# Four feed-forward stages: evictions of a pair ahead of its weight splits and conditioning step on VectorE

### Which function is being tuned?

```python
D_MODEL, SEQ, D_FF, FFN_HALF = 1024, 512, 2816, 0.5
def rmsnorm(x, g):
    xf = x.astype(jnp.float32)
    y = xf * lax.rsqrt(jnp.mean(xf * xf, axis=-1, keepdims=True) + NORM_EPS)
    return (y * g.astype(jnp.float32)).astype(x.dtype)
def swiglu(x, w_in, w_out):
    gate, up = jnp.split(x @ w_in, 2, axis=-1)
    return (jax.nn.silu(gate) * up) @ w_out
def macaron_layer(x, mixer, ...):        # two layers: four feed-forward stages
    x = x + FFN_HALF * rmsnorm(swiglu(rmsnorm(x, ffn1_pre_g), ffn1_w_in, ffn1_w_out), ffn1_post_g)
    x = x + rmsnorm(mixer(rmsnorm(x, mix_pre_g)), mix_post_g)
    x = x + FFN_HALF * rmsnorm(swiglu(rmsnorm(x, ffn2_pre_g), ffn2_w_in, ffn2_w_out), ffn2_post_g)
    return x
...
    cond = jax.nn.silu(c)
    for l in range(DEPTH):
        mod = cond @ w_ada[l] + b_ada[l]
        sh1, sc1, g1, sh2, sc2, g2 = [m[:, None, :] for m in jnp.split(mod, 6, axis=-1)]
```

### What does the change do?

In `ffn` of VectorE the call of `halve_to` moves from ahead of the two evictions of the pair to behind them, in all four feed-forward stages. ScalarE's half of the splits stays where it is.

```diff
             def ffn(s):
                 for m in range(NF):
-                    halve_to(ahead_of(s, 2 * m + 1))
                     g, u = scr["g", s, m], scr["u", s, m]
                     w.wait_ge(("proj", s, 2 * m), ("rs", s), *scr.before("g", s, m))
                     e.tensor_tensor(g, ps["proj", s, 2 * m][:], RS[:], ALU.mult).then_inc(
                         dve_done.did(("gate", s, m)))
                     w.wait_ge(("proj", s, 2 * m + 1), *scr.before("u", s, m))
                     e.tensor_tensor(u, ps["proj", s, 2 * m + 1][:], RS[:], ALU.mult).then_inc(
                         dve_done.did(("up", s, m)))
+                    halve_to(ahead_of(s, 2 * m + 1))
                     w.wait_ge(("silu", s, m), ("up", s, m))
                     e.tensor_tensor(g, g, u, ALU.mult).then_inc(dve_done.did(("prod", s, m)))
```

### What does the profiler show before the change?

One profiled execution on the slowest core, in us unless ns is written; L12 is line 12 of the kernel. 1 busy time (PEld: TensorE's weight loads), 2 busy tenths in 40 slices (PEclk: granted clock), 3 DMA queues, 4 the chain that ended last, 5 costly groups with the idle time before them and its releaser, 6 DMA issues.

```text
span 3431.9 us, 43947 instructions
## 1 busy us (share of the span) xinstructions
PE 3349.1 (98%) x18588; PEld 2701.2 (79%) x18588; DVE 1980.5 (58%) x2869; ACT 1354.4 (39%) x2048; POOL 30.2 (1%) x68
## 2 busy tenths in 40 slices
PE   8999999999999999999999999999999999999998
PEld 6888868788888888886688888757888877578887
DVE  6554687675546653435464435586665365766644
ACT  4332466443324332326443323364443233644433
POOL 0000003000000000000000000000000000000000
PEclk9999999999999999999999999999999999999999
DMA  5444330244443433230122334101322241023231
GB/s 191 146 147 145 127 117 3 89 134 147 146 143 117 161 109 99 89 99 31 38 93 98 99 98 147 56 32 57 103 98 98 80 147 62 14 80 98 94 103 56
DMA packets 93076, 342.28 MB, mean 100 GB/s; under 512 B 10320, under 2 KB 10832, under 8 KB 92368
## 3 DMA queue, kind: packets, MB, share of 16 engines
q1 hardware_dynamic: 92880, 339.48, 30.3%
HBM read 337.34 MB, written 2.10 MB: 99 GB/s over the span
## 4 chain that ended last, share of the span: by engine, by line
PE 86%; DVE 7%; ACT 5%; issue 1%; POOL 0%; DMA 0%; SPq 0%; DVEq 0%; ACTq 0%; POOLq 0%
PE ps L806 21%; PE ps L808 20%; PE ps L807 20%; PE ps L874 3%; PE ps L875 3%; PE ps L878 2%; PE ps L921 1%; PE ps L923 1%; PE ps L922 1%; ACT WK L2069 1%; DVE SPL L2175 1%; PE ps L1296 1%; PE ps L897 1%; PE ps L898 1%; PE ps L899 1%; ACT SPH L1541 1%
## 5 line engine op out<-in xcount | busy, mean ns | idle before, releaser
L2175 DVE TENSOR_TENSOR SPL<-RAW,SPH 128x1024 fp32r<-128x1024 f32 x522 | 635.8, 1224 | 933.2 <-ACT SPH L1541 933.1
L1541 ACT ACTIVATE SPH<-RAW 128x1024 fp32r<-128x1024 f32 x522 | 547.9, 1056 | 976.6 <-PE ps L808 869.8
L806 PE MATMUL ps<-HH,SPH 128*128 128x512 f32 x2328 | 920.2, 395 | 9.2 <-DVE SCR L2294 4.6
L808 PE MATMUL ps<-HH,SPL 128*128 128x512 f32 x2328 | 908.6, 390 | 0.0
L807 PE MATMUL ps<-HL,SPH 128*128 128x512 f32 x2328 | 908.6, 390 | 0.0
L806 PEld LDWEIGHTS ps<-HH,SPH 128*128 128x128 f32 x2328 | 438.1, 188 | 113.5 <-issue 11.1
L807 PEld LDWEIGHTS ps<-HL,SPH 128*128 128x128 f32 x2328 | 438.1, 188 | 94.0 <-issue 4.3
L808 PEld LDWEIGHTS ps<-HH,SPL 128*128 128x128 f32 x2328 | 438.0, 188 | 91.4
L806 PE MATMUL ps<-AH,SPH 128*128 128x512 f32 x996 | 389.4, 391 | 2.7 <-DVE AH L2524 2.7
L808 PE MATMUL ps<-AH,SPL 128*128 128x512 f32 x996 | 388.0, 390 | 0.0
L807 PE MATMUL ps<-AL,SPH 128*128 128x512 f32 x924 | 360.0, 390 | 0.0
(11 more groups left out here) (559 smaller groups left out, 4219.4 us busy)
## 6 DMA issues: line engine op xcount, KB each, us to landing
RAW<-in_ws SPq DMA_DIRECT2D x522, 512.0 KB, 3.3
RAW<-in_wa SPq DMA_DIRECT2D x96, 512.0 KB, 3.5
WK<-in_sm SPq DMA_DIRECT2D x2, 2784.0 KB, 10.6
WK<-in_cst SPq DMA_DIRECT2D x2, 1664.0 KB, 7.1
X<-in_x SPq DMA_DIRECT2D x8, 256.0 KB, 8.3
out<-X SPq DMA_DIRECT2D x8, 256.0 KB, 2.1
WK<-in_sm SPq DMA_DIRECT2D x1, 768.0 KB, 4.8
PCT<-in_pc SPq DMA_DIRECT2D x1, 349.0 KB, 2.9
```

The source lines that it names most:

```text
L806: e.matmul(out, wh, rhs[0], start=start, stop=False)
L808: mm = e.matmul(out, wl, rhs[0], start=False, stop=stop)
L1541: e.activation(SPH[:, q:q + 1024], RAW[:, r:r + 1024], ACT.Copy).then_inc(hi_ready.did(("hi", n)))
L2175: e.tensor_tensor(SPL[:, q:q + 1024], RAW[:, r:r + 1024], SPH[:, q:q + 1024].bitcast(F32), ALU.subtract).then_inc(lo_ready.did(("lo", n)))
```

### How long did it take before?

| | |
|---|---|
| median of 3 runs (lowest to highest) | 3439.57 us (3435.62 to 3443.04) |
| the profiled execution: its time, its span | 3433.62 us, 3431.9 us |
| TensorE busy, share of the span | 3349.1 us, 98% |
| VectorE busy, share of the span | 1980.5 us, 58% |
| ScalarE busy, share of the span | 1354.4 us, 39% |
| granted TensorE clock, share of full | 0.993 |
| TensorE (L806) waited for the eviction of a gate tile (L2294) | 4.6 us in all, 3 times, longest 2.4 us |
| TensorE (L788) waited for ADS (L2162) | 4.0 us in all, 3 times, longest 2.4 us |

### What did the forecast say?

TensorE, busy for 98% of the span, was taken as the bound. Waits at six chunks 28 us, plus 4.4 at the first stage's start, less 2 for evictions: about +30 us, 3470 us, range 3461 to 3479 us.

### Faster or slower?

Slower: a run takes 1.2% more time than it did.

The changed kernel takes 3478.22 us (median of 4 runs, 3476.33 to 3487.42); the kernel before, with one more run beside it, 3438.11 us (3435.62 to 3443.04). The ratio is 1.0120, 95% interval 1.0099 to 1.0142: 1.2% slower, 41 us. The forecast was 3470 us, 30 us slower.

What follows compares the result with a forecast made beforehand.

Steps and rivals of the forecast that it cites:

- The main cause: Last conditioning step of a batch: moved behind the eviction ending chunk c - 1, it makes TensorE wait for ADS at chunk c.
- The length of the waits: TensorE's wait for ADS at chunks 14, 30, 110, 126, 174, 190: 4.7 us each, 28 us for six batches.
- what a wait costs: TensorE at the six chunks: each 4.7 us wait counted as 4.7 us of time, 28 us in the sum.
- The start of the first stage: Chunk 6 needs both evictions, a conditioning step and a split: begins about 53.1 us, chunk 7 about 58.6, plus 4.4 us.
- The evictions given back: Other first evictions that TensorE waited for, outside the start of the first stage: give back about 2 us.
- the splits themselves stay in time: VectorE's weight splits: the next two chunks are already split by the pair's end, and a chunk takes about 5.5 us.

### Why the prediction had the cause right and its size too small

The forecast was 30 us slower, and it was 41. Its range ended at 3479 us, 39 us above the 3439.57 us that it started from. The cause was named; one cost was missing.

**The main cause.** The conditioning step that ends a batch makes ADS, which TensorE takes at the start of a chunk before it may go on. VectorE runs in order, and the change puts this step behind an eviction that can only start when the chunk before has ended. So TensorE waits for eviction, multiply-add, transpose and reduction. In the trace, six waits of 4.6 to 4.7 us appear, where the kernel before had one of 1.2 us at these chunks. With the order changed in those six pairs alone the kernel took 3474.33 us against 3434.95, 39 us slower; with it changed in the 82 others 3436.14 us, no difference.

**The length of the waits: right.** They were forecast as 4.7 us, from the durations 0.68, 1.28, 1.25 and 1.22 us and 0.3 us of signals, at six chunks, 28 us. Measured: 27.7 us. The 1.2 us that TensorE had waited at one of them before were not taken off.

**The step that failed: what a wait costs.** The sum took a wait of 4.7 us as 4.7 us of time, and put the slower matmuls behind it at nothing. It left out that the granted clock falls: behind the first wait it was 0.50 (1.2 GHz) for about 6 us of work, and the matmuls, 0.23 us apart at the upper level, came 0.43 us apart. Read from the distances between the places that take ADS, the slow matmuls behind the six waits cost 2.8, 1.5, 2.5, 2.9, 2.5 and 1.3 us, 13.5 us in all. A wait thus costs 4.6 us of idle time and on average 2.3 us of slow matmuls, 6.9 us. The experiment agrees: with the six waits filled by matmuls that fed nothing, so that TensorE was busy until ADS came, the clock behind the first was 1.00, its mean over the second and third feed-forward stages was 1.00 (0.98 and 0.99 unfilled), and the kernel took 1.0078 of the time before instead of 1.0120. The first three feed-forward stages took 387.9, 379.3 and 377.1 us with the change and 382.4, 373.8 and 373.1 us with the waits filled, 15.0 us less, of which 13.8 us lie behind the first of the filled waits.

The Trainium skill, page "TensorE: Matmul & The Clock Gate", section "What's actually happening", says that a gate lets through the full clock or half of it by how busy the array has been, with 1.2 GHz as the idle level. This trace agrees: 1.00 and 0.50 are the levels seen, and the fall is gone when the idle time is filled. The same page's section "HAM oscillation — how this bites in real kernels" describes a kernel whose repeated waits each lead to slow work behind them. This trace agrees here too: slow matmuls follow each of the six waits, 1.3 to 2.9 us of loss.

**The start of the first stage: right in its wait, short in its total.** The split of chunk 6 now waits for RS, two evictions and a conditioning step. Chunk 6 was forecast to begin at about 53.1 us (the terms given for it, 49.0 + 1.4 + 1.3 + 1.2, make 52.9) and began at 52.48 us, after a wait of 6.47 us. Chunk 7 was forecast 4.4 us later than before, at 58.6 us, and came 7.1 us later, at 60.94 us. This is the same step again: 4.1 us are the longer wait, and the other 3 us are slow matmuls behind it. With the order changed in the 82 pairs that end no batch, the same start made the stage only 5.7 us longer: the wait was as long, but the clock was back at 1.00 from 56 us on, where the changed kernel had slow matmuls until 58.6 us.

**The evictions given back: about right.** Forecast were 2 us from evictions that TensorE no longer waits for. With seven pairs left in the old order and 81 changed, the second and third feed-forward stages were 1.4 and 2.0 us shorter than before, 3.4 us, of which 0.6 us is a shorter wait for ADS. That leaves 2.8 us.

**That the splits themselves stay in time: right.** In the fourth feed-forward stage, which has no conditioning steps, all 22 pairs are changed, and the span from its start to the end grew by 0.4 us in 1679. The kernel with 81 pairs changed was not slower but 5 us faster (3429.95 against 3434.95 us).

**The sum, with what was measured:** 27.7 us of waits at six chunks, less 1.2 us that were there before, 13.5 us of slow matmuls behind them, 7.1 us at the start, less the 2.8 us of evictions: 44.3 us. The three stages together grew by 44.4 us in the profiled executions. The medians differ by 40 us, or 41 us by the ratio. The difference from 44 us is one of executions: the profiled one of the kernel before took 3433.62 us, 4.5 us under its median.

**Open.** Six equal waits cost between 1.3 and 2.9 us of slow matmuls, and no run tells what sets the amount. Even one and the same wait can come with or without the fall: behind 2.38 us at the start of the first stage the clock stayed at 1.00 in the kernel before and fell to 0.50 in the one with only the six pairs changed, which lost 1.7 us there. So single traces leave an uncertainty of a few us. The kernel with 81 pairs changed gained 5 us by the medians where its stages show 3.4; the rest is not traced to the change.

### What carries over to other kernels?

Judge an order change on an engine that is busy for 58% by each result that crosses to the bottleneck engine, not by its load: find the deadline of every one, also of rare ones (here 6 of 88 pairs), and ask what the instructions now ahead of it wait for. Work that can start early belongs ahead of a wait for the bottleneck engine's newest result. And when TensorE is to stand idle, look at the matmuls behind the wait before you price it at its own length: here waits of 4.6 us cost 1.3 to 2.9 us more.

### What did the runs show of the hardware?

Filling a wait with matmuls that feed nothing made the kernel faster: 19 matmuls in each of six waits took about 14 us off, as the granted clock stayed at 1.00 where it had been 0.50 behind the first idle time of 4.6 us. Unfilled, the six waits cost 1.3 to 2.9 us each on top of their length.

A shorter wait did not always bring the fall. TensorE waited 2.38 us at the start of the first stage both in the kernel before and in the kernel with only the six pairs changed. In the first the granted clock from 56 to 58 us was 1.00, and the wait cost no more than its own length; in the second it was 0.50, and 1.7 us were lost behind the wait.
